# A ring of six gathered expert rows in place of eight, in a two-block transformer kernel on one core

## What was changed

The ring has six places in place of eight. The tiles behind it stay where they were (`8 * ROW` is written out in both places), so the memory of the other two places is not used. Nothing else differs: the number of gathers, their order and size, and every instruction on the compute engines are the same, but places and semaphores go by n % 6 and GpSimd waits for row n - 6.

```diff
-ROWS = 8
+ROWS = 6
...
         gathered = work[:, 0:ROWS * ROW].rearrange("p (r n) -> p r n", r=ROWS)
-        base = ROWS * ROW
+        base = 8 * ROW
...
-        sq_late = work[:, ROWS * ROW:ROWS * ROW + C * T]
+        sq_late = work[:, 8 * ROW:8 * ROW + C * T]
```

## What the kernel has to compute

```python
def peer_ffn(hn, w_peer_q, sub_keys1, sub_keys2, expert_u, expert_v):
    ...
    eidx = jnp.take_along_axis(cidx, pos, axis=-1).reshape(T, PEER_HEADS * PEER_TOPK)
    gates = jax.nn.softmax(sc, axis=-1).reshape(T, PEER_HEADS * PEER_TOPK)
    ...
    act = jax.nn.gelu(jnp.einsum('nkd,nd->nk', expert_u[e], xt), approximate=False)
    return jnp.einsum('nk,nkd->nd', g * act, expert_v[e])
```

## Baseline

| | before |
|---|---|
| median of 3 runs | 1382.1 us (1381.37 to 1382.83) |
| profiled execution, its own time | 1380.82 us |
| its span, first to last instruction | 1379.1 us, 18980 instructions |
| busy: PE, DVE, ACT, POOL | 1213.9, 879.7, 666.3, 270.1 us |
| indirect gathers (queue q0) | 268.45 MB in 36864 packets |
| block loads and others (queue q1) | 107.85 MB in 30128 packets |
| mean DMA rate over the span | 274 GB/s |

### Profiler output for the unedited kernel

The page is one execution under the profiler, slowest core; times in us unless marked ns, Lnnn a source line. Parts: engine busy times, 40 slices in busy tenths (PEclk is TensorE's granted clock), DMA queues, the critical chain, the costliest instruction groups (busy, mean ns, idle before and its releaser), DMA issues.

```text
span 1379.1 us, 18980 instructions
## 1 busy us (share of the span) xinstructions
PE 1213.9 (88%) x6346; PEld 847.5 (61%) x6346; DVE 879.7 (64%) x1912; ACT 666.3 (48%) x1449; POOL 270.1 (20%) x301
## 2 busy tenths in 40 slices
PE   6999988877887778778788777999999999999998
PEld 4888884322222223323223223999999989999986
DVE  6753596666666667776666545477846647666664
ACT  5645555444444434554444444244435565444453
POOL 4000033333333333343333330000000020000000
PEclk9999999999999999999999999999999999999999
DMA  6431469999999999999999994355554345455563
GB/s 224 127 104 62 131 252 390 421 422 421 421 421 422 422 421 421 394 422 422 422 421 422 421 422 180 108 163 188 168 160 132 109 137 190 160 182 181 181 205 106
DMA packets 67355, 378.32 MB, mean 274 GB/s; under 512 B 7488, under 2 KB 7616, under 8 KB 34384
## 3 DMA queue, kind: packets, MB, share of 16 engines
q0 software_dynamic: 36864, 268.45, 46.9%
q1 hardware_dynamic: 30128, 107.85, 24.1%
q10 hardware_dynamic: 288, 1.08, 0.2%
HBM read 376.30 MB, written 1.05 MB: 274 GB/s over the span
## 4 chain that ended last, share of the span: by engine, by line
PE 52%; DMA 33%; DVE 6%; ACT 5%; issue 4%; SPq 0%; DVEq 0%; ACTq 0%
DMA work<-in_rows,work 32%; PE ps L528 27%; PE ps L868 7%; PE ps L934 4%; DVE w_lo L355 1%; PE ps L576 1%; ACT work L1345 1%; PE ps L577 1%; PE ps L578 1%; ACT work L1338 1%; ACT work L1341 1%; PE ps L767 1%; DVE work L1977 1%; DVE work L2142 1%; PE ps L1011 1%
## 5 line engine op out<-in xcount | busy, mean ns | idle before, releaser
L868 PE MATMUL ps<-work 128*128 128x512 f32 x1024 | 504.1, 625 | 128.2 <-ACT work L1345 128.1
L868 PEld LDWEIGHTS ps<-work 128*128 128x128 f32 x1024 | 182.0, 193 | 446.0 <-ACT work L1345 295.4
L1977 DVE CUSTOM_DVE_ANT_0 work<-work,ps 128x1024 f32<-128x1024 f32 x256 | 312.4, 1220 | 215.2 <-DMA work<-in_rows,work 213.9
L478 POOL DMA_INDIRECT work<-in_rows,work x256 | 244.6, 956 | 571.1 <-PE ps L868 393.5
L355 DVE TENSOR_TENSOR w_lo<-ring,w_hi 128x1024 fp32r<-128x1024 f32 x198 | 242.8, 1232 | 127.8 <-ACT w_hi L347 126.0
L528 PE MATMUL ps<-x_lo,w_hi 128*128 128x256 f32 (+2 forms) x1224 | 297.7, 285 | 0.9 <-DVE x_lo L372 0.9
L347 ACT ACTIVATE w_hi<-ring 128x1024 fp32r<-128x1024 f32 x198 | 206.2, 1052 | 67.2 <-PE ps L934 24.5
L528 PEld LDWEIGHTS ps<-x_lo,w_hi 128*128 128x128 f32 x1224 | 232.3, 193 | 1.7 <-DVE x_lo L372 1.3
L1338 ACT ACTIVATE work<-work,peer_root 128x1 f32<-128x1 f32 x256 | 75.1, 293 | 316.8 <-DVE work L1977 316.5
L528 PE MATMUL ps<-x_hi,w_hi 128*128 128x256 f32 (+2 forms) x760 | 190.7, 294 | 3.7 <-DVE w_lo L355 3.5
L528 PEld LDWEIGHTS ps<-x_hi,w_hi 128*128 128x128 f32 x760 | 143.7, 193 | 8.9 <-DVE w_lo L355 3.9
(11 more groups left out here) (328 smaller groups left out, 1230.4 us busy)
## 6 DMA issues: line engine op xcount, KB each, us to landing
ring<-in_stream SPq DMA_DIRECT2D x198, 512.0 KB, 3.5
work<-in_rows,work POOLq DMA_INDIRECT x256
res<-in_tokens SPq DMA_DIRECT2D x4, 272.0 KB, 3.3
gain_rows<-in_gain_rows SPq DMA_DIRECT2D x1, 1024.0 KB, 9.7
out_dram<-work SPq DMA_DIRECT2D x4, 256.0 KB, 2.3
work<-in_kiwi ACTq DMA_DIRECT2D x1, 544.0 KB, 3.6
work<-in_keys SPq DMA_DIRECT2D x1, 512.0 KB, 8.7
work<-in_gain ACTq DMA_DIRECT2D x1, 512.0 KB, 4.2
```

Of the source, the lines that this page charges most:

```text
L478: g.indirect_dma_start(out=gathered[:, n % ROWS, :], out_offset=None, in_=rows_dram, in_offset=bass.IndirectOffsetOnAxis(ap=expert[:, n:n ...
L868: last = mm(ps[:, Y_BANK[t] + j, :], diag[:, n % DIAGS, :], gathered[:, n % ROWS, D + 512 * j:D + 512 * j + 512], start=False, stop=k == S ...
L1977: v.tensor_tensor_reduce(R["product"][:, D * (n % 2):D * (n % 2) + D], gathered[:, n % ROWS, 0:D], ps[:, bank:bank + 2, :].rearrange("p b ...
```

## Forecast, written ahead of the run

The prediction took the gather stage to be bound by the DMA transfer of rows. 5.0 us at the restart plus 1.2 at the long detour gave 6.2, so 1382.1 became 1388.3 us, range 1385.3 to 1393.0.

## Measured

The edit hardly moved the run time (+0.5%).

The ring of six is slower: 1387.81 us (median of 5 runs, 1387.31 to 1389.18) against 1381.37 (5 runs, 1380.56 to 1382.83) on the same chip, a ratio of 1.005 with a 95% interval of 1.0033 to 1.0068. That is 6.4 us by the medians; 6.2 was forecast. The profiled execution has a span of 1385.7 us where the kernel before had 1379.1.

The account below looks back on a forecast made before the run.

Parts of the forecast that it names:

- Two rows fewer ahead of the restart: Gather start: six rows instead of eight moved before row 0 is used, so later rows come two paces later, 5.0 us.
- An unqueued row: Issue to dot of a row that finds the DMA queue empty: 5.5 us, within 4.7 to 6.39.
- The steady state: Gathers after the restart: a round of 14.93 us covers hold plus unqueued row, 10.1 us, so no cost.
- the usual detours: Where ACT turns to another chain's exponential: longest usual hold 7.48 us, 13.0 with an unqueued row, under 14.93; no cost.
- the prediction's own signs of being wrong: Wrong if the steady pace changes, row 0 is used earlier, or DMA share gaps show at the usual detours.
- The long detour: At row 140: after a hold of 11.00 us row 147 lands late, costing 1.24 us (0.4 to 2.1).
- The 0.33 that the sum takes off: Delay already present at the long detour with eight places, 0.33 us, subtracted from the 1.57 us lateness.
- What comes late next does not add: Behind row 147: further late rows cost nothing, because PE's backlog is worked off while it waited.
- The sum: Whole kernel: 5.0 at the restart plus 1.2 at the long detour, 6.2 us slower.
- The usual detours run dry too: Rival, chance 0.14: a nearly empty queue means 8.25 us per row, so detours cost more; 12.7 us slower, 1394.8 us.
- The hiccups go: Rival, chance 0.08: eight late landings from row 68 on vanish with the shorter queue, gaining 7.6 us; 1380.7 us.
- An earlier start: Rival, chance 0.10: a block load of queries waits less without rows 6 and 7, at most 2.6 us; 1385.7 us.

Follow-up runs that it names:

- e9: The kernel before (eight places), unchanged, profiled a second time for the spread of its stretches: 1383.15 us.
- e6: The kernel before, with the norm's root for the meta tokens done one detour earlier, at row 124: 1382.7 us, ratio 1.0002.
- e2: The kernel before with eight places kept, but from row 48 on each row waits for row n - 6: 1384.40 us, ratio 1.0028.
- e10: The same kernel as e2 run once more, against the kernel before: 1384.31 us, ratio 1.002.
- e1: The kernel before with eight places kept, only rows 6 and 7 held back until rows 0 and 1 are used: 1384.42 us, ratio 1.0027.
- e3: The changed kernel with a ring of seven places, against the kernel before: 1382.87 us, ratio 1.001.
- e4: The kernel before plus a ninth place for row 8 alone, in the queries' memory: 1376.03 us, ratio 0.997.
- e5: The ring of six with the norm's root for the meta tokens done one detour earlier, at row 124: 1389.2 us, ratio 1.0051 against the kernel before.
- e7: The changed kernel with a ring of five places, against the kernel before: 1409.83 us, ratio 1.0205.

## Afterwards

### Why the prediction was right

*Two rows fewer ahead of the restart, 5.0 us: right.* The first reissue came at the same moment, the pace was the same behind it, and the start grew from 118.78 to 123.78. That this one pair of executions gives 5.0 to the digit is luck. Up to row 14 the shift was 3.5 us, and at row 15 a late landing (3.96 us behind row 14) brought the rest. Row 15 is late with eight places as well (3.14 to 4.04 us behind row 14 in e9, e6, e2 and e10), and only in the first profiled execution of the kernel before it is not; so that step does not belong to the change. What shows the term are the means, 5.2 from three executions against five, and the experiments: e1 has the term alone, 5.1, e3 one place of it, 2.5, and e4 the reverse, 2.3 for the gap that was left.

*An unqueued row, 5.5 us: right,* 5.43 at row 6, in e1 too. The estimate from the fit of the Trainium skill ("DMA: Bandwidth & Descriptors", section "Anatomy of one DMA — SWDGE (gpsimd) path") was 5.3, and these rows agree with it to 0.1 us.

*The steady state and the usual detours, nothing: right for six places, with little to spare.* Rows 48 to 128 hold five detours and take 201.69 us against 201.76. One of the prediction's own signs of being wrong did show, though: gaps in the DMA share behind usual detours (0.91 and 0.89), with 0.6 us lost behind the one of row 125. And the margin was not the one that the prediction named. It compared hold plus a lone row's time with the round; e5 shows that the row behind a starved one is late where that sum still fits. The sign stood in the earlier trace rows already: row 9's dot is 3.58 us behind row 8's, while the prediction took the pace from the 2.50 of row 10.

*The long detour, 1.24 us: the mechanism right, the size too small.* From row 141 to row 149 it measured 1.55 in the changed kernel, 2.5 and 2.6 in e2 and e10. Row 147 came 16.42 behind row 141 where 16.5 was forecast. Two steps failed. The 0.33 that the sum takes off did not go: row 149 is as late as before (2.86 behind row 148 against 2.89). And "What comes late next does not add" holds in the changed kernel, where row 148 was issued 2.19 us behind row 147 and came in time, but not in e2 and e10, where it was issued 1.4 behind and came 1.3 and 0.8 late.

*The sum, 6.2 us:* row 255's dot came 6.94 later in the profiled execution, the stretch behind it was 0.34 shorter, and the medians differ by 6.4. Counted from row 0's dot the gathers take 648.0 us against 641.1 and 641.95 in the two executions before, so 6.1 to 7.0 more. The interval of the ratio, 4.6 to 9.4 us, is wide; that the sum is met to 0.2 us is more than its terms are known to.

*The rivals.* "The usual detours run dry too" did not happen with six places: row 35 was in time with 7.36 us. Its price of some 8 us for a row in company was nevertheless the right one, and it governs from five places down. "The hiccups go" fell: six of the eight stand at the same rows with nearly the same size, and rows 156 and 179, which are in time now, are replaced by rows 157 and 165 (2.99 and 3.51 us). "An earlier start" fell: row 0's dot is at 206.11 against 206.13.

### What to carry to other kernels

The depth of a prefetch ring pays in two places, and each has its own sum: what is fetched ahead of the first release (each place less costs one full transfer where the transfers then run out, as six and seven places show) and the longest hold. For the second, ask that hold plus the time of a transfer in company (7.4 to 8.5 us here), not of a lone one (5.4), fits in one round of the ring; a queue that runs dry once costs the late transfer and, in two of the three traces that show the long detour with a window of six, part of the one behind it. Before making a ring deeper for good, look whether one more buffer for the first round alone, in memory that is free just then, fills the gap.

### What was not expected of the hardware

- The second row after an empty queue lands 3.1 to 4.1 us behind the first when it is issued 1.4 to 1.7 behind it, where 2.49 is the pace of the full queue (rows 7, 148, 132, 19 in six, e2, e5, e7). Issued 2.19 behind, row 148 of the ring of six came 2.48 behind. Why was not tried.
- With fewer rows in flight the rate falls quickly: 421 GB/s in most slices with six places, about 400 with five, 334 in the window above with four. Issue to dot over the pace gives the rows in flight, 10.27/2.49 = 4.1 with six and 8.1/3.34 = 2.4 with four.
- The hiccups of about 0.95 us go mostly by row number: rows 90, 114, 201 and 224 have one in the kernel before, in the ring of six, in the ring of seven and in e4, at times up to 7 us apart. They are not fixed, however: row 156 has one in all executions whose long detour starved no row, and none in six, e2 and e5 (in e10, which starved too, 0.7 us). Their cause stays open.
- The stretch behind the gathers takes 527, 530 or 532 us with the same instructions, as the mean granted clock in the 20 us above is 1.00, 0.91 or 0.83. That this is most of the spread of single runs is likely but not shown, since few runs have a trace; it is why 1 to 2 us were read from dots and not from times.
